# Decay bias of a forgetting attention: two eight-row halves in one 40-row fp32r product

### What does this kernel compute?

```python
FOX_HEADS, FOX_DH = 8, 128
def fox_attention(q, k, v, f_logit):
    scale = 1.0 / math.sqrt(dh)
    c = jnp.cumsum(jax.nn.log_sigmoid(f_logit), axis=1).transpose(0, 2, 1)
    ...
    def block(args):
        qi, ci, blk = args
        s = jnp.einsum('bhqd,bkhd->bhqk', qi, k32) * scale
        s = s + ci[..., None] - c[:, :, None, :]
        s = jnp.where(kpos[None, :] <= qpos[:, None], s, -jnp.inf)
        p = jax.nn.softmax(s, axis=-1)
        return jnp.einsum('bhqk,bkhd->bqhd', p, v32)
```

### What was edited?

NEGC and PICKH become fp32r tiles and are used with 40 rows instead of 8. Rows 0 to 7 of NEGC hold the scaled sum rounded to fp32r, rows 32 to 39 what the rounding left, the rows between are zero. PICKH gets a one in row h and in row 32 + h, taken from a new small tile PICKS of two 8x8 identities. The product per block stays one instruction in the source.

```diff
+        BIAS, PICKS = 32 + FOX, at("PICKS", [P, FOX], 118.375)
...
-   pe.matmul(scores_of(i, n), PICKH[0:FOX, :], NEGC[0:FOX, 0:n], start=False, stop=True) \
+   pe.matmul(scores_of(i, n), PICKH[0:BIAS, :], NEGC[0:BIAS, 0:n], start=False, stop=True) \
...
-   dve.tensor_scalar(PICKH[0:FOX, :], ONES[0:FOX, :], IDENT[0:FOX, h:h + 1], None, ALU.mult) \
+   dve.tensor_scalar(PICKH[0:BIAS, :], ONES[0:BIAS, :], PICKS[0:BIAS, h:h + 1], None, ALU.mult) \
...
    dve.memset(PAIRS[:, :, :], 0.0)
+   dve.memset(NEGC[0:BIAS, :].bitcast(F32), 0.0)
+   dve.memset(PICKS[0:BIAS, :], 0.0)
    dve.memset(MASKC[:, :], 0.0).then_inc(*masks_set.up("zero"))
    dve.wait_ge(*masks_set("zero"))
+   dve.tensor_copy(PICKS[0:FOX, :], IDENT[0:FOX, 0:FOX])
+   dve.tensor_copy(PICKS[32:BIAS, :], IDENT[0:FOX, 0:FOX])
...
-   dve.tensor_scalar(NEGC[0:FOX, :], low_f, -math.sqrt(P), None, ALU.mult).then_inc(*fdec.up("neg"))
+   dve.tensor_scalar(NEGC[0:FOX, :], low_f, -math.sqrt(P), None, ALU.mult).then_inc(*fdec.up("high"))
+   dve.wait_ge(*fdec("high"))
+   dve.scalar_tensor_tensor(out=NEGC[32:BIAS, :], in0=low_f, scalar=-math.sqrt(P), in1=NEGC[0:FOX, :].bitcast(F32),
+                            op0=ALU.mult, op1=ALU.subtract).then_inc(*fdec.up("neg"))
```

More of the change, by code:

```diff
@@ L1584, in mixer2 @@
         FQ, FK, FV = at("FQ", [P, S], 48), at("FK", [P, S], 50), at("FV", [P, TT, P], 52)
-        MASKC, NEGC, PICKH = at("MASKC", [P, 10 * P], 54), at("NEGC", [P, S], 59), at("PICKH", [P, P], 61)
+        MASKC, NEGC, PICKH = at("MASKC", [P, 10 * P], 54), at("NEGC", [P, S], 59, F32R), at("PICKH", [P, P], 61, F32R)
+        BIAS, PICKS = 32 + FOX, at("PICKS", [P, FOX], 118.375)
         LEVELS, RESET = at("LEVELS", [P, 8, P], 61.5), at("RESET", [P, S], 65.5)
```

### What did one profiled run look like?

How to read it: one execution, slowest core, us unless ns; L and a number is a source line. 1 busy time by engine, 2 the same in 40 slices (tenths; PEclk the granted TensorE clock), 3 DMA queues, 4 the chain that set the end, 5 groups by cost and what they waited for, 6 DMA issues and landing times.

```text
span 3193.4 us, 32763 instructions
## 1 busy us (share of the span) xinstructions
PE 3033.0 (95%) x13526; PEld 2436.2 (76%) x13526; DVE 1128.5 (35%) x1951; ACT 1044.2 (33%) x1360; POOL 1243.8 (39%) x932
## 2 busy tenths in 40 slices
PE   7999988998999899998999979999989989989998
PEld 5888856766888688886888857887868868768886
DVE  6344034963113311104321056666651141142201
ACT  3222133333224422214222144444432243332221
POOL 2444523232122344543544423343424434444442
PEclk9999989899999999999999989999999999999999
DMA  6544212111111222221222221221212222212222
GB/s 249 202 192 178 93 65 72 54 53 40 50 51 57 74 95 93 103 95 66 93 106 93 93 76 53 80 80 66 80 53 93 102 78 91 87 68 104 93 95 77
DMA packets 41702, 290.46 MB, mean 91 GB/s; under 512 B 4561, under 2 KB 6865, under 8 KB 9426
## 3 DMA queue, kind: packets, MB, share of 16 engines
q1 hardware_dynamic: 36320, 257.17, 22.5%
q10 hardware_dynamic: 5234, 31.20, 2.5%
HBM read 286.26 MB, written 2.10 MB: 90 GB/s over the span
## 4 chain that ended last, share of the span: by engine, by line
PE 88%; DVE 6%; ACT 3%; DMA 1%; POOL 1%; issue 1%; ACTq 0%; SPq 0%; DVEq 0%
PE PS L208 24%; PE PS L210 24%; PE PS L209 24%; PE PS L856 2%; PE PS L1642 2%; PE PS L1405 1%; DVE TR L355 1%; ACT WHI L181 1%; PE PS L452 1%; PE PS L1659 1%; PE PS L230 1%; PE PS L1432 1%; POOL WLO L194 1%; PE PS L2226 1%; PE PS L1658 1%
## 5 line engine op out<-in xcount | busy, mean ns | idle before, releaser
L194 POOL TENSOR_TENSOR WLO<-RAW,WHI 128x512 fp32r<-128x512 f32 x928 | 1243.6, 1372 | 1912.0 <-ACT WHI L181 1912.0
L208 PE MATMUL PS<-AHI,WHI 128*128 128x512 f32 x2328 | 944.4, 406 | 46.4 <-DVE ALO L364 18.5
L210 PE MATMUL PS<-AHI,WLO 128*128 128x512 f32 x2328 | 920.7, 396 | 0.0
L209 PE MATMUL PS<-ALO,WHI 128*128 128x512 f32 x2328 | 919.9, 395 | 0.0
L181 ACT ACTIVATE WHI<-RAW 128x2048 fp32r<-128x2048 f32 x232 | 443.4, 1912 | 527.8 <-DMA RAW<-in_weights 505.0
L208 PEld LDWEIGHTS PS<-AHI,WHI 128*128 128x128 f32 x2328 | 445.2, 191 | 156.3 <-issue 49.5
L209 PEld LDWEIGHTS PS<-ALO,WHI 128*128 128x128 f32 x2328 | 445.9, 192 | 95.8 <-issue 6.5
L210 PEld LDWEIGHTS PS<-AHI,WLO 128*128 128x128 f32 x2328 | 444.7, 191 | 96.1
L208 PE MATMUL PS<-HHI,WHI 128*128 128x512 f32 x704 | 274.0, 389 | 0.3 <-DVE MOD L460 0.3
L210 PE MATMUL PS<-HHI,WLO 128*128 128x512 f32 x704 | 273.9, 389 | 0.0
L209 PE MATMUL PS<-HLO,WHI 128*128 128x512 f32 x704 | 273.9, 389 | 0.0
(11 more groups left out here) (388 smaller groups left out, 3616.0 us busy)
## 6 DMA issues: line engine op xcount, KB each, us to landing
RAW<-in_weights SPq DMA_DIRECT2D x232, 1024.0 KB, 4.8
MW<-in_w_mod ACTq DMA_DIRECT2D x10, 2560.0 KB, 9.9
MWF<-in_w_mod SPq DMA_DIRECT2D x8, 1024.0 KB, 15.2
MW<-in_w_mod SPq DMA_DIRECT2D x1, 2560.0 KB, 29.4
X<-in_xT SPq DMA_DIRECT2D x1, 2048.0 KB, 14.1
out_xT<-X ACTq DMA_DIRECT2D x8, 256.0 KB, 2.0
MEMT<-in_memT ACTq DMA_DIRECT2D x1, 1024.0 KB, 5.2
MASKB<-in_consts ACTq DMA_DIRECT2D x1, 576.0 KB, 6.2
```

The costliest lines, as they stand in the source:

```text
L194: m = pool.tensor_tensor(WLO[:, n % SLOTS, cols], RAW[:, n % SLOTS, cols], WHI[:, n % SLOTS, cols].bitcast(F32), ALU.subtract)
L208: pe.matmul(out, WHI[:, slot, cols], hi, start=first, stop=False)
L209: pe.matmul(out, WHI[:, slot, cols], lo, start=False, stop=False)
L210: return pe.matmul(out, WLO[:, slot, cols], hi, start=False, stop=last)
```

### How long did it take before?

| | |
|---|---|
| median time | 3196.01 us |
| the profiled execution's own time | 3194.86 us |
| its span | 3193.4 us |
| mean granted clock of TensorE | 0.967 |
| TensorE products busy | 3033.0 us, 95% |
| VectorE busy | 1128.5 us, 35% |
| ScalarE busy | 1044.2 us, 33% |
| GpSimd busy | 1243.8 us, 39% |
| chain that ended last | TensorE 88%, VectorE 6%, ScalarE 3% |
| score products, lines 1658 and 1659 | 64 records each, 1% of the chain each |

### What did the forecast say?

The prediction took TensorE to bound the stage: 12.3 us saved on bias products less 2.5 us of added VectorE work, about 10 us gained, giving 3186 us, between 3176 and 3195 us; chance of faster by over 0.2% 0.66.

### Faster or slower?

About level: a run takes 0.34% less time than it did.

| | before | after |
|---|---|---|
| median time | 3196.01 us | 3186.24 us |
| lowest to highest | 3192.76 to 3198.31 us | 3182.3 to 3187.54 us |
| ratio of after to before, 95% interval | | 0.9966 [0.9954, 0.9978] |
| the profiled execution's span | 3193.4 us | 3180.8 us |
| TensorE products busy | 3033.0 us, 95% | 3017.9 us, 95% |

The change saves 9.8 us by the medians, 7.0 to 14.7 us by the interval. The two profiled executions lie 12.6 us apart; the one of after is the fastest of its seven.

A forecast was written before the change was run, and what follows sets the result against it.

The forecast's parts named there:

- TensorE as the bound, with no wait behind it: Score stage, 1990 to 2340 us: TensorE busy all 350 us, so time removed comes off the end unless a new wait appears.
- The size of the fp32r product: Four bias products a head: 2.92 us becomes 1.33 us, saving 1.6 us a head and 12.7 us in eight.
- The reserve for the 128-key block: Bias product of the 128-key block: if it gains nothing from fp32r, the saving is 11.4 us instead of 12.7 us.
- The fixed part, put down to the alternation of few rows and 128 rows: Each bias product: 0.20 us independent of the keys, kept because few-row products still alternate with 128-row score products.
- The strongest way to the other side: Each fp32/fp32r change costs TensorE 0.2 us, eight a head, 12.8 us back; slow tiny start instructions, 4.8 us in all; 3201 us.
- The way in the other direction: Bias products: the fixed 0.20 us belongs to fp32 and goes as well, gain nearer 18 us.
- The added work at the start: Five VectorE instructions at the start of the stage, on the chain through VectorE, paid in full: 2.5 us.
- The sum: Whole kernel: 12.3 us saved less 2.5 us added, a gain of about 10 us, to 3186 us.

### Why was the prediction right?

The kernel became faster by 9.8 us because the product that adds the decay bias to the scores takes 1.35 us a head in fp32r where it took 2.92 us in fp32, on the engine that bounds the stage. With that product alone put back to fp32 the kernel took 3195.39 us, a ratio to the kernel before of 0.9991 with an interval that includes 1; in fp32r over 8 rows, without the low halves, measured against the same runs of before, it took 3182.85 us. With the product stretched over 128 rows, so that the precision alone differs, fp32 took 3183.37 us and fp32r 3169.77 us.

TensorE as the bound, with no wait behind it: right. TensorE was busy for all of 1990 to 2340 us before and 348.3 of 350 us after. The two kernels with 128 rows lie 13.6 us apart, and their products differ by 12.6 us by the chain, so the time removed reaches the end in full.

The size of the fp32r product: right in mechanism and size. The forecast split each product in a fixed 0.20 us and a part per key, kept the first and took a quarter of the second: 0.25, 0.36, 0.31 and 0.41 us. Measured were 0.25, 0.36, 0.31 and 0.43 us, 1.35 us against a forecast of 1.33 us. The reserve for the 128-key block, that it might gain nothing, wasn't needed: it went from 0.41 to 0.25 us, and to 0.06 us with all 128 rows.

The fixed part, put down to the alternation of few rows and 128 rows: an assumption then, shown now, with one narrowing, that 96 rows count as 128. With the bias product stretched over all 128 rows by zeros it fell away, in fp32r (3169.77 us, 0.9919 [0.9904, 0.9934] of before) and in fp32 (3183.37 us, 0.9961 [0.9946, 0.9976]) alike. In the traces it is the weight load of 0.18 us: with 128 rows the load begins 0.28 to 0.59 us before the product ahead ends and is hidden, with 40 rows 0.07 us before it and lies open. The Trainium skill, "TensorEngine Tiling (Array Packing)", section "Tiling Modes" with its Key Properties, says that changing the tiling mode of the array drains it, and lists modes of 128, 64 and 32 rows. The runs agree: 64 rows pay 0.20 us and 96 rows nothing, which fits 96 rows running in the mode of 128. The strongest way to the other side, a price for each change between fp32 and fp32r, did not happen: with 128 rows the two alternate eight times a head, and the largest difference against fp32 throughout is 0.05 us, on the score product behind the shortest bias product (0.70 us instead of 0.65 us). The way in the other direction, a fixed part that belongs to fp32 and goes with it, did not happen either, as the fp32r products kept it; by the prediction's own terms (12.7 us, 6.4 us for 32 times 0.20 us, less 2.5 us) that gain is 16.6 us and not the 18 us given.

The added work at the start, forecast as 2.5 us paid in full: the one mis-sized term. It was 1.48 us from the first decay operation to the first level product, and 0.8 us of that reached what follows. The 1.48 us is a net of two things that were not foreseen. Writing the scaled sum took 1.30 us instead of 0.41 us and the subtraction 1.63 us instead of the 0.68 us of its kind, as both fell into a GpSimd batch that runs from 1911.30 to 1917.31 us; the additions thus cost 3.6 us. But they also pushed the first head's keys out of that batch, and these got 2.0 us shorter. Before, the batch ran from 1910.36 to 1915.80 us, and the keys' operations took 1.71 and 1.48 us beside it. That the batch is the cause, and not the fp32r output, is read from the traces alone: the first rewriting of PICKH, outside a batch, takes 0.27 us with an fp32r output as it did without. The Trainium skill, "SBUF — State Buffer", section "SBUF: two separate sides", says that VectorE and GpSimd share a pair of ports under an exclusive lock, which an instruction that takes it holds to its end, and that of VectorE's operations those with two inputs in SBUF, against a GpSimd instruction that reads SBUF, and those in a two-port mode need it. The traces agree: the same operations are 0.69 and 0.54 us long outside the batch, and an operation on 128x8 elements takes 1.12 us inside it. Of the 1.48 us the granted clock then gave 0.7 us back: the products behind the start ran at 0.50 for about 4.4 us before and for about 3.1 us after, so the next level product followed after 7.88 us instead of 8.58 us, and after 7.83 to 7.97 us in all seven profiles with the added work. Why the clock rose sooner is not shown.

The sum, 3186 us, met the measured 3186.24 us closer than its terms deserve. As measured, they make 12.6 less 0.8, 11.8 us; the medians show 9.8 us, with an interval of 7.0 to 14.7 us, and two kernels whose bias products cost the same, in fp32r over 8 and over 64 rows, came out 14.9 and 15.0 us below their runs of before. So that 9.8 us came so near to the forecast 10 us is luck. The run that has the dearer start and the fp32 product came out 2.3 us below the kernel before, where the start alone says 0.8 us above. So no run shows the start's price in the time; only the traces show it. That profile has the unchanged part behind the stage shorter by 4 us, more than the price that was looked for.

### What carries over to other kernels?

A small product that sits between full ones on a TensorE-bound path has two prices: the streaming, which fp32r makes four times smaller than fp32, and a change of the array's row setting, about 0.2 us on entering and again on leaving; both can be read from the chain by comparing products of different widths. Rows of zeros up to 96 or 128 remove the second price at no cost to TensorE, which here was worth another 11.6 us by the chain (13.1 us between the medians with 8 and with 128 rows, 11.1 us between those with 64 and with 96), nearly as much as the change of precision. Splitting a value in two fp32r halves cost TensorE nothing here, as 40 rows take what 8 take; how much accuracy the low half buys is not measured.

### What did the runs show of the hardware?

A product over 96 rows runs as one over 128, and 8, 40 and 64 rows cost the same as each other: 0.25 us for 128 keys in fp32r against 0.06 us. With the full rows, fp32r products of 128 columns take a quarter of what those of 512 take (0.06 and 0.23 us), so down to 128 columns short products lose nothing of the rate. In fp32 a product leaves two loads and two passes, and the 0.20 us is paid once for both. The penalty also lands on what follows, on an fp32 score product (1.05 us instead of 0.86 us) and on a transpose (0.48 us instead of 0.33 us for three).

In the last head, after idle stretches of up to 1.8 us, the mean granted clock was 0.62 over the value products in the profile before (3.87 us) and 0.70 with fp32 over 40 rows put back (3.45 us); in the six other profiles the same products took 2.4 us. The idle stretches ahead were the same in both kernels that are compared here, so what decides it is not shown; it is worth 1.5 us on these products in a single profile, of which the next wait took 0.5 us back, and must be taken out before two of them are subtracted.
